# A decoder layer on eight cores: GpSimd adds the masked exponentials of two key blocks ahead of the denominators

### What is the reference?

```python
def sliding_window_sink_attention(q, k, v, sinks):
    ...
    kcat = jnp.concatenate([jnp.pad(kb, pad)[:, :-1], kb], axis=2)  # (B,nb,2*BLOCK,KV,hd)
    vcat = jnp.concatenate([jnp.pad(vb, pad)[:, :-1], vb], axis=2)
    scores = jnp.einsum('bnqkgd,bnjkd->bnkgqj', qb, kcat).astype(jnp.float32) * (HEAD_DIM ** -0.5)
    ...
    scores = jnp.where(valid[None, :, None, None], scores, NEG_INF)
    sink = sinks.astype(jnp.float32).reshape(1, 1, KV_HEADS, Q_PER_KV, 1, 1)
    m = jnp.maximum(jnp.max(scores, axis=-1, keepdims=True), sink)
    p = jnp.exp(scores - m)
    probs = p / (jnp.sum(p, axis=-1, keepdims=True) + jnp.exp(sink - m))
    out = jnp.einsum('bnkgqj,bnjkd->bnqkgd', probs.astype(v.dtype), vcat)
```

### What does the change do?

GpSimd adds the two key blocks' masked exponentials into a new tile `Es_v` (bf16, two buffers in space that is free in this stage), and TensorE makes the denominators from the sum in two products of 512 columns for four. The sums of blocks 0 and 1 stand in GpSimd's queue in the last tile of FFN 1, each later one two blocks ahead, between `root` and `mix_finish`. The load of one later weight page, which shares space with the first buffer, waits for the last denominators.

```diff
+        Es_v = [v.rearrange("p (k n) -> p k n", k=2) for v in (W[:, 19 * PG + 1024:20 * PG], aTt[:, 4096:5120])]
...
-                e.wait_ge(*at("mask", (n, 1)))
-                for jj in range(2):
-                    for kv in range(2):
-                        ins = e.matmul(ps[kv * 64:(kv + 1) * 64, b + 1, :], lhsT=ones[:], rhs=E_v[ie][:, jj, kv, :], start=(jj == 0), stop=(jj == 1))
+                e.wait_ge(*at("esum", n))
+                for kv in range(2):
+                    ins = e.matmul(ps[kv * 64:(kv + 1) * 64, b + 1, :], lhsT=ones[:], rhs=Es_v[n % 2][:, kv, :], start=True, stop=True)
...
+            def esum(n):
+
+                e.wait_ge(*at("mask", (n, 1)))
+                if n == 0:
+                    e.wait_ge(*at("values", 0))
+                elif n == 1:
+                    e.wait_ge(*at("down", (0, last0, 2, 1)))
+                else:
+                    e.wait_ge(*at("denom", n - 2))
+                e.tensor_tensor(out=Es_v[n % 2], in0=E_v[e_slot(n)][:, 0, :, :], in1=E_v[e_slot(n)][:, 1, :, :], op=ALU.add).then_inc(*up("esum", n))
...
                     elif i == 19:
-                        e.wait_ge(*at("scores", (31, 1)))
+                        e.wait_ge(*at("denom", 31))
...
                             for kind, blk in down_steps(f, t, b, h):
                                 step(f, t, kind, blk)
+                            if f == 0 and t == last0 and (b, h) in ((2, 0), (2, 1)):
+                                esum(h)
...
                     if n:
                         root((n - 1) % 4, ("mix", n - 1))
+                    if n + 2 < NOWN:
+                        esum(n + 2)
+                    if n:
                         mix_finish(n - 1)
```

### Where does the old version spend its time?

The page is one execution under the profiler, slowest core; times in us unless marked ns, Lnnn a source line. Parts: engine busy times, 40 slices in busy tenths (PEclk is TensorE's granted clock), DMA queues, the critical chain, the costliest instruction groups (busy, mean ns, idle before and its releaser), DMA issues.

```text
span 2301.0 us, 30888 instructions; the slowest of 8 cores (2292.6 to 2301.0 us)
## 1 busy us (share of the span) xinstructions
PE 2202.0 (96%) x10900; PEld 1033.2 (45%) x10900; DVE 1316.7 (57%) x2025; ACT 582.8 (25%) x883; POOL 388.1 (17%) x448
## 2 busy tenths in 40 slices
PE   2989999999999999998999997999999999999997
PEld 1434444444444555553444443444444444444443
DVE  4316876767675876546678764545454545454514
ACT  4114111111111111145676661111111111111110
POOL 4004311111110110002443442101010101010101
PEclk9999999999999999999999998999999999999998
DMA  9994433434342434635975566222121213121300
GB/s 247 188 178 156 132 128 112 134 104 142 97 142 80 164 115 138 161 91 138 240 190 162 147 151 169 71 77 78 69 78 69 83 65 87 60 87 60 105 1 37
DMA packets 124823, 272.33 MB, mean 118 GB/s; under 512 B 10432, under 2 KB 58688, under 8 KB 124544
## 3 DMA queue, kind: packets, MB, share of 16 engines
q1 hardware_dynamic: 86640, 157.55, 23.4%
q0 software_dynamic: 29392, 97.79, 16.7%
q10 hardware_dynamic: 8640, 15.02, 1.8%
HBM read 232.04 MB, written 75.51 MB: 134 GB/s over the span
## 4 chain that ended last, share of the span: by engine, by line
PE 88%; DMA 3%; DVE 3%; issue 3%; POOL 1%; ACT 1%; SPq 1%; DVEq 0%; ACTq 0%; POOLq 0%
PE ps L311 49%; PE ps L318 26%; PE ps L405 4%; PE ps L336 3%; PE ps L345 3%; DMA t_W<-adaT 1%; DVE t_stt L745 1%; PE ps L374 1%; DMA scr_x<-t_xs 1%; PE ps L361 1%; PE ps L379 1%; SPq L1216 0%; DMA scr_n<-t_xs 0%; DMA t_xs<-x_c 0%; PE ps L388 0%
## 5 line engine op out<-in xcount | busy, mean ns | idle before, releaser
L311 PE MATMUL ps<-t_hT,t_W 128*128 128x512 bf16 (+1 forms) x5968 | 1241.4, 370 | 19.5 <-DVE t_aT L741 19.5
L311 PEld LDWEIGHTS ps<-t_hT,t_W 128*128 128x128 bf16 x5968 | 584.3, 98 | 673.6 <-issue 31.3
L318 PE MATMUL ps<-t_W,t_aT 128*128 128x512 bf16 x2860 | 623.0, 380 | 7.7 <-DVE t_aT L741 7.7
L741 DVE TENSOR_TENSOR t_aT<-ps,t_sg 128x512 bf16<-128x512 f32 (+1 forms) x374 | 248.0, 664 | 559.5 <-ACT t_sg L532 559.4
L532 ACT ACTIVATE t_sg<-ps 128x512 bf16<-128x512 f32 (+1 forms) x374 | 216.0, 578 | 1307.5 <-PE ps L311 1212.3
L318 PEld LDWEIGHTS ps<-t_W,t_aT 128*128 128x128 bf16 x2860 | 280.2, 98 | 346.2 <-issue 10.9
L1050 POOL TENSOR_TENSOR t_rs<-t_rs,t_mhalf 128x1 f32<-128x1 f32 x187 | 165.4, 884 | 1432.8 <-DVE t_rs L752 1432.1
L745 DVE BATCH_NORM_STATS2 t_stt<-t_xs 128x6 f32<-128x512 f32 x366 | 234.4, 682 | 47.3 <-DMA t_xs<-x_c 19.0
L985 DVE TENSOR_TENSOR ps<-ps,t_gate 128x512 f32<-128x512 f32 x122 | 84.8, 695 | 194.1 <-PE ps L318 194.1
L538 ACT ACTIVATE t_hT<-t_hT,t_msc 128x512 bf16<-128x512 bf16 (+1 forms) x124 | 86.5, 780 | 146.5 <-DMA t_hT<-scr_n 146.5
L405 PE MATMUL ps<-t_W,t_aT 128*128 128x512 bf16 x512 | 115.7, 379 | 0.0
(11 more groups left out here) (125 smaller groups left out, 1066.2 us busy)
## 6 DMA issues: line engine op xcount, KB each, us to landing
t_xs<-scr_x SPq DMA_DIRECT2D x92, 512.0 KB, 4.6
scr_x<-t_xs POOLq DMA_DIRECT2D x65, 512.0 KB, 3.1
t_xs<-x_c SPq DMA_DIRECT2D x57, 512.0 KB, 4.4
t_xs<-adaT SPq DMA_DIRECT2D x48, 512.0 KB, 4.3
t_W<-wgu POOLq DMA_DIRECT2D x44, 512.0 KB, 11.4
out_c<-t_xs POOLq DMA_DIRECT2D x32, 512.0 KB, 3.0
scr_n<-t_xs ACTq DMA_DIRECT2D x53, 256.0 KB, 2.0
t_hT<-scr_n SPq DMA_DIRECT2D x52, 256.0 KB, 6.0
```

Source lines behind the costliest of these rows:

```text
L311: ins = e.matmul(ps[:, b + gu, 0:T], lhsT=W[:, o:o + 128], rhs=H[0][:, 0:T // 32, kc, :], start=(kc == 0), stop=(kc == 7))
L318: ins = e.matmul(ps[:, k, :], lhsT=aT[:, fc, b * 128:(b + 1) * 128], rhs=W[:, o:o + 512], start=(fc == 0), stop=(fc == NFC - 1))
L741: e.tensor_tensor(out=aT[:, fc, 0:T], in0=ps[:, b + 1, 0:T], in1=sgt[:, fc % 2, 0:T], op=ALU.mult).then_inc(*up("act", (f, t, fc)))
```

### What were the times without the change?

| | before |
|---|---|
| time, median of 3 runs | 2634.78 us |
| the three runs | 2457.42, 2634.78, 2731.78 us |
| the profiled execution's own time, its span | 2302.57 us, 2301.0 us |
| granted clock of the cores in it | 0.986 to 0.992 |
| busy in it: PE, DVE, ACT, POOL | 2202.0, 1316.7, 582.8, 388.1 us |

### Did it help?

Change in run time: +0.7%.

The changed kernel takes 2320.31 us in the median of 6 runs (2319.14 to 2558.35), the kernel before 2380.94 us in 6 runs (2303.38 to 2731.78). Then the changed kernel lies at 2319.14 to 2321.28 us, the kernel before at 2303.38 to 2304.47 us, and the ratio is 1.007, 95% interval 1.0052 to 1.0088. The change makes the kernel slower by 0.7%, some 16 us.

The account below looks back on a forecast made before the run. TensorE, busy 290.75 of 300 us, was taken to bound the stage; 7.4 us of products leave and the addition adds nothing, giving 2,627 us. The range, 2,400 to 2,740 us, came from three earlier timed runs.

Parts of the forecast that it names:

- It hides: GpSimd's added 128x1024 addition, 2.35 us a block, fits its 2.81 us wait for ScalarE; TensorE needs the sum one block later.
- in the first block: First sum near 1035.2 us, TensorE ready at 1033.69 us: a 1.5 us wait, taken up by its 4.39 us VectorE wait.
- The rival named: VectorE and GpSimd slow each other in SBUF, 2.35 us a block reaching TensorE: 75 us, 2,710 us; slower by over 2%: 0.11.
- The gain: Two of four denominator products leave TensorE's queue each block: 0.23 us, over 32 blocks 7.4 us.
- the forecast of 0.3% less: Whole kernel: the sum of the terms stays at -7.4 us, 0.3%, as the addition hides.
- less than 2%: Whole kernel's time stays within 2%, chance 0.77; faster by over 2% 0.12, slower by over 2% 0.11.

### Why was the prediction wrong?

**The main cause** is a collision between GpSimd and VectorE. GpSimd's addition of the exponentials (2.12 us) runs in the very time in which VectorE centres a row block; the centring takes 2.74 us in place of 1.28 us, VectorE is busy 42.9 us more in all, the multiplication by the reciprocal and ScalarE's scaling come late, and TensorE waits for them: 31.4 us in the stage for 14.6 us. With the addition alone, its result unused, the kernel took 2324.90 us (ratio 1.0091), 20 us more; with other work on VectorE just ahead of the centring, 1.4 us a block, and no addition at all, 2322.12 and 2323.58 us. With the centring moved ahead of the masks, out of the addition's way, the kernel took 2313.68 us with the change and 2319.11 us without it: there the change was a gain of 5.4 us. The 95% intervals of the ratios of these last two overlap (1.0028 to 1.0062 and 1.0044 to 1.0166); the first two runs carry the cause.

**"It hides" is the step that failed.** The prediction set the addition into GpSimd's idle time before ScalarE's result came, saw that TensorE needs the sum a block later, and called it free. Both facts held: TensorE waited for a sum once, in the first block, 1.3 us (1.5 us were forecast), the next wait, for VectorE, took that up as forecast (3.2 us for 4.4), and the addition took 2.12 us (2.35 us). Its start was read 0.4 us early, as GpSimd held a small power until 1157.85 us, 0.43 us after the masks; that changes nothing. What was not asked is what VectorE does in that idle time. It held the centring, 1.28 us, which itself filled the wait for the reciprocal with 0.42 us to spare in that block and 0.7 us in the mean. An addition that is free on its own engine was paid for on another.

```profile
1156.80 1.05 POOL L1050 TENSOR_TENSOR t_rs<-t_rs,t_mhalf 128x1 f32<-128x1 f32 x1
1157.94 1.28 DVE L756 SCALAR_TENSOR_TENSOR t_xs<-t_xs,t_mv,t_crow 128x1024 f32<-128x1024 f32 x1
1159.64 0.69 DVE L894 TENSOR_TENSOR t_aT<-ps,t_sg 128x512 bf16<-128x512 f32 x1 [0.42 <-ACT t_sg L610]
```

**The trace before had shown it.** VectorE's normalisation L761, by the tile that it reads (count: shortest/median/longest ns, first and last start):

```profile
L761 DVE TENSOR_SCALAR t_n<-t_xs,t_mv,t_rs x86: 796/804/900, 97.9 to 2123.1; 128x1024 bf16<-128x1024 f32 x86
L761 DVE TENSOR_SCALAR t_n<-t_W,t_mv,t_rs x4: 2179/2181/2183, 1174.3 to 1297.4; 128x1024 bf16<-128x1024 f32 x4
```

One form at 804 ns and at 2,181 ns. The long ones start while the addition that GpSimd already made (the shift of the rows) is running, all four 0.73 us after its start:

```profile
1173.61 2.35 POOL L1090 TENSOR_TENSOR t_xs<-t_xs,t_gate 128x1024 f32<-128x1024 f32 x1 [3.42 <-ACT t_xs L616]
```

This one ends at 1175.96 us; the first of the four long ones, from 1174.34 us, at 1176.52 us, 0.56 us later. It is the meeting and not the other tile that makes them long: in the changed kernel the same four start 0.2 us after the addition, end 0.55 us behind it, and take 2.68 us. Those lines would have given the price: an instruction of VectorE that met an addition on GpSimd grew by 1.4 us here.

**The rival named was the right one, and too dear.** The prediction gave the mutual slowing as its strongest way to a slower kernel, at the whole 2.35 us a block on TensorE's path, 75 us. The stretch was up to 2.2 us, 41 us in all 32 blocks, and the addition by itself cost 20 us, about half of that, as VectorE had waits to give: ahead of the row blocks' additions and ahead of the multiplication by the reciprocal they fell by 31 us together in the stage (35.2 to 20.9 us, 20.5 to 3.4 us).

**The gain was mis-sized.** The prediction held that what leaves TensorE's queue leaves the time, and put the two products fewer at 7.4 us. The step between the first denominator and the first numerator did fall from 0.46 to 0.24 us a block, but without any addition the two products made the kernel quicker by only 3.5 us (ratio 0.9985): TensorE's waits in the stage grew by 4.5 us, from 14.6 to 19.1. A stage whose bounding engine is 97% busy still has others close behind it.

**The sum after the fact.** TensorE's listed waits grew by 16.8 us. The granted clock over 1,060 to 1,370 us fell from 0.99 to 0.97, about 6 us by an estimate from these two numbers, and the products took 7 out of TensorE's queue. That is the 16 us measured, as far as such an account goes. With the 1.4 us of other work on VectorE and no addition the waits grew by 12.9 us and the clock read 0.97 as well, about 19 us for the 18 measured: the lower clock does not need the addition. Why it fell is not shown; in both runs TensorE waited more.

**The level.** The measured 2320 us lies below the range, and that has another reason than the collision. The time of 2,627 us and its range of 2,400 to 2,740 us were taken from the three timed runs, 2457.42 to 2731.78 us, and the profiled 2302.57 us was set aside; three later runs of the same kernel took 2303.38 to 2304.47 us. From the profiled time the forecast of 0.3% less would have been 2,295 us. That the change moved the time by less than 2%, to which 0.77 was given, came true by luck: a loss of 20 us and a gain of 4 us, both small, stand in the place of a gain alone.

**With the Trainium skill.** The Trainium skill, "SBUF — State Buffer", section "SBUF: two separate sides", says that on the engines' side of SBUF only the port pair shared by VectorE and GpSimd causes contention: the pair is an exclusive lock, it goes for a whole instruction to whichever starts first, an instruction of VectorE takes part in a mode that uses both ports, or with two SBUF inputs against a GpSimd instruction that reads SBUF, and the other one waits. The runs agree on which are hit: the centring, with two operands in SBUF, went from 1.28 to 2.74 us, while the row statistics, with one, and the additions that read PSUM kept their times. They agree that the loser waits: the centring ended 1.08 to 1.10 us after the addition in all 25 meetings. On who wins they agree where VectorE starts well ahead (its L830, by 0.45 us, below: there the addition waited); in three of the 25 the centring's record starts 0.13 to 0.27 us before the addition's, and it was still the centring that waited.

### What carries over to other kernels?

Before moving work to an idle GpSimd, look at what VectorE runs in that stretch and search the trace for a VectorE form with two durations: the longer one, where it stands beside a GpSimd instruction, shows the price. Then ask whether the stretched instruction fills a wait or ends one; here it filled the wait for a reciprocal almost to the brim, so that of 41 us more on VectorE 20 went into the end time. A reorder that takes such an instruction out of the collision has to leave its other readers in time: of the two orders tried here, the centring ahead of the masks cost 14 us by itself, and the centring behind the multiplication by the reciprocal ended at 2344.60 us, held up through ScalarE's queue.

### What did the runs show of the hardware?

Beside the additions on GpSimd the centring went from 1.28 to 2.74 us in the mean, but not every instruction of VectorE grows. In one block with the centring moved ahead of the masks:

```profile
1161.72 0.69 DVE L885 TENSOR_TENSOR t_sg<-ps,t_small 128x512 f32<-128x512 f32 x1
1162.01 2.13 POOL L1094 TENSOR_TENSOR t_W<-t_aT 128x1024 bf16<-128x1024 bf16 x1 [0.98 <-DVE t_aT L878]
```

The denominators' addition (L885), with one operand in PSUM, overlaps the sum (L1094) and stays at 0.69 us. With the centring behind the multiplication by the reciprocal, two masks (L878, both operands bf16 in SBUF) met the shift of the rows on GpSimd and took 1.90 us for 1.29:

```profile
1159.26 2.36 POOL L1101 TENSOR_TENSOR t_xs<-t_xs,t_gate 128x1024 f32<-128x1024 f32 x1 [3.96 <-ACT t_xs L616]
...
1160.87 1.90 DVE L878 TENSOR_TENSOR t_aT<-t_aT,t_W 128x1024 bf16<-128x1024 bf16 x2
```

In these meetings it was VectorE's instruction that grew; the additions kept 2.11 to 2.36 us. It also goes the other way round. In the same run VectorE's last step of a LayerNorm (L830, two operands in SBUF) once started 0.45 us before the shift; it kept its 1.27 us, and the shift took 3.05 us for 2.35:

```profile
1065.30 1.27 DVE L830 SCALAR_TENSOR_TENSOR t_xs<-t_xs,t_rs,t_lnb 128x1024 f32<-128x1024 f32 x1
...
1065.75 3.05 POOL L1101 TENSOR_TENSOR t_xs<-t_xs,t_gate 128x1024 f32<-128x1024 f32 x1 [3.27 <-ACT t_xs L616]
```

In the trace before, two additions of GpSimd (L1069, 2.35 us alone) likewise took 3.15 us where a step L830 that had begun earlier was still running.
